# A weight stream stored chunk after chunk instead of partition after partition

### What is the reference?

```python
mod = silu(c) @ w_ada + b_ada                       # 2048 x 12288
h = rms_norm(x, norm_g[0]) * (1 + mod[1]) + mod[0]
q, k, v, p, gb, gc, hc, gl = split(h @ w_in)        # 2048 x N_IN
# three branches: dilated window attention, pooling means, short convolution
merged = g0 * br_a + g1 * br_b + g2 * br_c          # w_pool_br, w_conv_br, w_attn_br
x = x + mod[2] * rms_norm(merged @ w_o, norm_g[1])
up = h2 @ w_up                                      # 2048 x 11264
f = (gelu(conv(up)[:DFF]) * conv(up)[DFF:]) @ w_down  # 5632 x 2048
x = x + mod[5] * rms_norm(f, norm_g[3])
```

### Which lines change?

The host keeps the chunks as an array of 672 x 128 x 1024 and hands it over as it is, without the padding. A transfer reads chunks 2m and 2m+1, which are 1 MB without a gap; for each partition it reads two pieces of 4 KB that lie 512 KB apart, and neighbouring partitions' pieces of one chunk touch. Destination, size, number and order of the transfers, all waits and all other instructions stay.

```diff
-PITCH = 1024
...
-    rows = np.zeros((P, NCH * CW + PITCH), np.float32)
-    rows[:, :NCH * CW].reshape(P, NCH, CW)[:] = chunks.transpose(1, 0, 2)
-    return rows
+    return chunks
...
-            pair = a["weights"][:, 2 * m * CW:(2 * m + 2) * CW].rearrange("p (i n) -> p i n", i=2)
+            pair = a["weights"][2 * m:2 * m + 2].rearrange("i p n -> p i n")
             sp.dma_start(raw2[slot], pair).then_inc(raw_in[slot], 16)
```

### What does the profiler show before the change?

How to read it: one execution, slowest core, us unless ns; L and a number is a source line. 1 busy time by engine, 2 the same in 40 slices (tenths; PEclk the granted TensorE clock), 3 DMA queues, 4 the chain that set the end, 5 groups by cost and what they waited for, 6 DMA issues and landing times.

```text
span 1087.6 us, 12685 instructions; the slowest of 8 cores (1083.4 to 1087.6 us)
## 1 busy us (share of the span) xinstructions
PE 982.1 (90%) x4680; PEld 623.6 (57%) x4680; DVE 745.8 (69%) x953; ACT 617.1 (57%) x828; POOL 101.8 (9%) x117
## 2 busy tenths in 40 slices
PE   4577879999999987989997898999999999999997
PEld 0135555565577554656664565666666666666654
DVE  1334443332378486838778877999999999988875
ACT  1312222112377474747664667888888788766763
POOL 3000010000110262020003200000011000000000
PEclk9758998888889998989999997999999999999999
DMA  9999999999999999999999999999999999999997
GB/s 288 323 348 331 340 341 332 333 310 313 337 332 339 322 328 339 345 327 332 343 338 330 345 338 339 339 339 336 336 340 337 329 343 343 328 343 337 336 338 272
DMA packets 51776, 361.33 MB, mean 332 GB/s; under 512 B 7033, under 2 KB 7299, under 8 KB 8111
## 3 DMA queue, kind: packets, MB, share of 16 engines
q1 hardware_dynamic: 48928, 352.88, 96.0%
q0 software_dynamic: 2784, 7.62, 2.2%
q10 hardware_dynamic: 2, 0.01, 0.0%
HBM read 359.29 MB, written 1.20 MB: 331 GB/s over the span
## 4 chain that ended last, share of the span: by engine, by line
PE 46%; DMA 35%; DVE 13%; ACT 3%; issue 2%; POOL 1%; DVEq 0%; ACTq 0%; POOLq 0%
DMA raw<-in_weights 32%; PE Y L457 9%; DVE wlo L1691 9%; PE Y L459 9%; PE Y L458 9%; DMA bias_cols<-in_b_cols 3%; PE S L700 3%; PE M L700 3%; ACT whi L1291 2%; DVE t L1574 2%; PE S L457 1%; PE S L458 1%; PE S L459 1%; PE Y L716 1%; PE S L716 1%
## 5 line engine op out<-in xcount | busy, mean ns | idle before, releaser
L1691 DVE TENSOR_TENSOR wlo<-raw,whi 128x1024 fp32r<-128x1024 f32 x480 | 585.1, 1261 | 153.7 <-ACT whi L1291 143.9
L1291 ACT CAST whi<-raw 128x1024 fp32r<-128x1024 f32 x480 | 490.1, 1053 | 261.6 <-DMA raw<-in_weights 228.8
L457 PE MATMUL Y<-whi,hMh 128*97 128x512 f32 x672 | 274.3, 408 | 22.8 <-DVE wlo L1691 21.9
L459 PE MATMUL Y<-wlo,hMh 128*97 128x512 f32 x672 | 266.1, 396 | 0.0
L458 PE MATMUL Y<-whi,hMl 128*97 128x512 f32 x672 | 265.7, 395 | 0.0
L457 PEld LDWEIGHTS Y<-whi,hMh 128*97 128x97 f32 x672 | 110.1, 164 | 90.6 <-DVE wlo L1691 48.1
L459 PEld LDWEIGHTS Y<-wlo,hMh 128*97 128x97 f32 x672 | 109.9, 164 | 46.9
L458 PEld LDWEIGHTS Y<-whi,hMl 128*97 128x97 f32 x672 | 110.3, 164 | 41.7 <-issue 1.3
L700 PE MATMUL M<-raw,cZ 128*32 128x512 f32 (+1 forms) x480 | 70.6, 621 | 19.5 <-DMA raw<-in_weights 19.5
L700 PE MATMUL S<-raw,cZ 128*32 128x512 f32 (+1 forms) x352 | 54.0, 659 | 14.1 <-DMA raw<-in_weights 14.0
L955 POOL TENSOR_TENSOR f_sb<-t,t 128x388 f32<-128x388 f32 x11 | 22.7, 2060 | 322.8 <-DVEq L1578 322.8
(11 more groups left out here) (371 smaller groups left out, 1038.8 us busy)
## 6 DMA issues: line engine op xcount, KB each, us to landing
raw<-in_weights SPq DMA_DIRECT2D x336, 1024.0 KB, 17.2
xW<-in_xW POOLq DMA_DIRECT2D x4, 1024.0 KB, 23.8
x<-in_xN POOLq DMA_DIRECT2D x1, 512.0 KB, 9.6
k_s<-in_k_cache POOLq DMA_DIRECT2D x1, 390.0 KB, 11.5
v_s<-in_v_cache POOLq DMA_DIRECT2D x1, 384.0 KB, 15.0
out_y<-mg SPq DMA_DIRECT2D x3, 128.0 KB, 2.3
vn<-in_w_pool_grp POOLq DMA_DIRECT2D x2, 128.0 KB, 7.2
counts<-in_counts POOLq DMA_DIRECT2D x1, 194.0 KB, 16.4
```

What stands on the lines that cost most here:

```text
L457: pe.matmul(dst, xh, hi, start=first, stop=False, skip_group_check=True)
L459: return pe.matmul(dst, xh, lo, start=False, stop=last, skip_group_check=True)
L1291: act.copy(whi[m % HI], raw[n % RAW]).then_inc(w_hi, 1)
L1691: dve.tensor_tensor(wlo[n % RAW], raw[n % RAW], whi[m % HI], ALU.subtract).then_inc(w_lo, 1)
```

### How long did it take before?

| | before |
|---|---|
| time, median of 3 runs | 1092.56 us |
| the profiled execution: its own time | 1089.41 us |
| its span, slowest core (core 7) | 1087.6 us |
| spans of the 8 cores | 1083.4 to 1087.6 us |
| mean granted TensorE clock, die 0 / die 1 | 0.962 / 0.946 |
| busy: TensorE / VectorE / ScalarE / GpSimd | 982.1 / 745.8 / 617.1 / 101.8 us |
| issues of weight transfers, each 1024 KB | 336 |

### What was expected?

The prediction took the weight stream to bound the kernel. To 1092.6 us it added 8 us for packets, a quarter of about 35 us, and nothing for place: about 1100 us, range 1066 to 1130 us.

### What happened to the run time?

Run time went up by 2.0%.

| | before | after |
|---|---|---|
| time, median of 4 runs each | 1092.02 us (1090.3 to 1094.27) | 1114.12 us (1113.02 to 1115.71) |
| span of the profiled execution, slowest core | 1087.6 us (core 7) | 1113.9 us (core 4) |
| spans of the 8 cores | 1083.4 to 1087.6 us | 1107.8 to 1113.9 us |
| mean granted clock, die 0 / die 1 | 0.962 / 0.946 | 0.960 / 0.941 |
| packets | 51,776 | 94,784 |

The change made the kernel slower by 22 us: the ratio is 1.0196, with a 95% interval of 1.0169 to 1.0224. In the two profiled executions all eight cores got slower, by 20 to 29 us, and the granted clock hardly moved, so neither one core nor TensorE's clock explains it. The slowest cores' spans differ by 26 us there, because the profiled execution of before (1089.41 us) was faster than its four timed ones, and that of after was the slowest of its four.

A forecast was written before the change was run, and what follows sets the result against it.

The forecast's parts named there:

- The weight stream bounds the kernel: Whole kernel: DMA engines busy 99 to 100% of the time, ScalarE waiting for weights, VectorE following closely.
- A packet costs about 13 ns of one engine beside its bytes, 35 us in all if none is hidden: Weight queue: 43,008 more packets over 16 engines, priced from the two large queues, about 35 us if nothing is hidden.
- I count a quarter, 8 us: Weight queue: most of the added packet cost disappears while engines wait for memory; a quarter counted, 8 us.
- Second, place: I count nothing for it: Weight reads: one unbroken megabyte instead of 128 places 2.7 MB apart; no row priced it, nothing counted.
- The rival way in the forecast: Weight stream: unbroken megabyte lifts 332 to about 340 GB/s, saving 26 us, about 1067 us; faster by over 0.3%: chance 0.32.

### Why was the prediction right in its direction and wrong in its size?

**The main cause.** The weight stream bounds the kernel, and the change doubled its data packets from 43,008 of 8 KB to 86,016 of 4 KB. That costs about 22 us, 8.2 ns of a DMA engine's time for each further packet. The cost stands in the trace's records of the single packets. The commonest duration is 309 ns for 8 KB, 159 ns for 4 KB and 84 ns for 2 KB, which is 75 ns for each 2 KB and 9 ns for each packet; 43,008 x 9 ns over 16 engines are 24 us. The times agree with it. With the same unbroken megabyte read in pieces of 8 KB the kernel took 1092.7 us, as before; when only the target in SBUF broke these pieces in two, it took 1111.1 us; and with pieces of 2 KB in the changed layout it took 1153.2 us. The place in memory moved the time far less: by nothing at 8 KB, and by about 6 us at 4 KB.

**"The weight stream bounds the kernel": right.** The DMA engines stayed 99 to 100% busy and delivered 328 GB/s instead of 335 between 30 and 1000 us. ScalarE's, VectorE's and TensorE's waits for the stage ahead each grew by about 23 us, and VectorE's busy time in that stretch fell from 678.0 to 659.7 us.

**"A packet costs about 13 ns of one engine beside its bytes, 35 us in all if none is hidden": the right kind of cost, too large.** It was worked out from the totals of two queues, whose shares are rounded to a tenth of a per cent; with 2.15% or 2.25% in place of 2.2% it comes to about 8 or 18 ns. The records give 9 ns, which is 24 us in all; the times give 8.2 ns of one engine per packet between 8 and 4 KB, and 7.3 ns between 4 and 2 KB. The trace before held this price too: its weight queue has 192 packets of 2 KB with a commonest duration of 84 ns, beside 309 ns for 8 KB.

**"I count a quarter, 8 us": this is the step that failed.** The argument was that the engines also wait for memory, and that most of a packet's cost disappears under that wait. No figure stood behind the quarter. Measured, nothing was hidden between 8 and 4 KB: for each 8 KB moved, the packets took 76 ns beyond their commonest duration before and 78 ns after, so the wait stayed and the further 9 ns came on top. The kernel lost 22 us, 14 us more than forecast, beside 24 us from the price of 9 ns. Of the two errors, the price of 13 ns was too high and the quarter too low, and the second was the larger: 22 us are 63% of the assumed 35 us. The profile before held a warning: with the engines 99 to 100% busy there was no idle time in which a further packet could be put. Such a share alone shows neither that a packet's cost is hidden nor that it isn't, since whatever waits for memory lies inside each packet's time. The upper end of the forecast range, 1130 us, did hold the full 35 us; the middle of it did not.

**"Second, place: I count nothing for it": right at 8 KB.** Blocks of pairs in one place against rows spread over the array, both with 8 KB pieces, gave a ratio of 1.000 (0.9988 to 1.0011). The Trainium skill, DMA: Bandwidth & Descriptors, section Latency and other measured facts, advises for large power-of-two pitches to pad the row pitch by a few KiB or to lay tiles out contiguously; these two runs agree that, here, the padded rows and the contiguous blocks are equally fast. The rival way in the forecast, a rate of 340 GB/s from the unbroken megabyte, did not come: the mean stayed at 332 GB/s. Between 700 and 900 us the blocks were read at 341 GB/s against 337 to 338, without a shorter span. With pieces of 4 KB the place did count: the new one took 1114.1 us and the spread rows 1120.7 us.

The Trainium skill, DMA: Bandwidth & Descriptors, section Why small descriptors are slow (HBM only), gives a fixed overhead of about 3 cycles a packet beside one cycle for each 32 bytes. An estimate from it: 2 x (128 + 3) cycles against 256 + 3 is 1.2% more for 4 KB pieces, about 13 us, and 4 x (64 + 3) against 259 is 3.5%, about 38 us, for 2 KB. The measured 2.0% and 5.6% have the same sign and the same growth, and are 1.6 to 1.7 times as large. In the packet records the fixed part is 9 ns beside 300 ns for 8 KB, 3%, where the estimate has 3 beside 256 cycles, 1.2%.

**What stays open.** Runs that halve the packets without the change's jumps at the source lost 16 us (one transfer for each chunk, 1108.0 us) and 19 us (only the target broken, 1111.1 us), of the 22 us of the change. The rest may come from reading each partition's two pieces 512 KB apart, but the 95% intervals of the change's ratio and of the first of these runs just touch (from 1.0169, and up to 1.0170), and that run also changed the size of a transfer. With spread rows and broken pieces the kernel took 1120.7 us, and why is open: its packets took no longer than the others' of 4 KB. The 9 ns stand in packets of every size and in both places, and also in the completion writes of 4 bytes; which part of the DMA path spends them was not tried. SyncE also needed longer to issue a transfer: 368 ns against 328 in the median and 17.2 us against 0.9 at most, and 3.1 us in the median with pieces of 2 KB. The DMA engines stayed busy meanwhile, and the packet records account for the loss without it, but no run tested it.

### What carries over to other kernels?

In a kernel whose DMA engines are busy all the time, count packets as well as bytes: store what one transfer fetches so that each partition's part is one unbroken piece at both ends, in memory and in SBUF. To price a layout first, compare the durations of packets of different sizes in the trace: the further packets, times what one costs beside its bytes, over 16 engines, were 24 us here and the kernel lost 22. Here 8 KB instead of 4 KB was worth 2%, and 4 KB instead of 2 KB a further 3.5%. With pieces of 8 KB, blocks of one transfer each and long padded rows were equally fast; other layouts were not tried.

### What did the runs show of the hardware that had not been expected?

- A packet's fixed cost is visible far above small sizes. Going from 8 to 4 KB added 22.1 us for 43,008 packets, although each still carried 4 KB. The commonest durations, 309, 159 and 84 ns for 8, 4 and 2 KB, have the same 9 ns in each.
- A break at the target alone is enough to double the packets: with an unbroken 8 KB at the source and two 4 KB places in SBUF the page counts 94,784 packets, as with a break at the source, and the time was 1111.1 us.
- Time that packets spend beyond their commonest duration did not hide the added cost from 8 to 4 KB: for each 8 KB it was 76 ns before and 78 ns after. From 4 to 2 KB it fell to 72 ns, and the loss was 39 us where the fixed 9 ns alone would be 48.
- Twice as many transfers, with 5,376 more completion writes of 9 ns each, did not make the kernel slower: one transfer for each chunk took 1108.0 us and one for each pair 1114.1 us, both with 4 KB pieces.
